# Conditioning matmul split: 2048 columns in the first stage, 4096 in pieces inside the mixer's units

### What does this kernel compute?

```
mod_p = jax.nn.silu(c_prompt) @ w_mod[l] + b_mod[l]
mod_s = jax.nn.silu(c_sample) @ w_mod[l] + b_mod[l]
shift1, scale1, gate1, shift2, scale2, gate2 = jnp.split(mod[:, None, :], 6, axis=-1)
u = x * (1.0 + scale1) + shift1
p = u @ w_in                          # 3584 columns, split between conv and recurrence
...                                   # short convolution | HGRN2 recurrence, joined as mix
x = _layer_norm(DEEPNORM_ALPHA * x + gate1 * (mix @ w_out), ln_g[0], ln_b[0])
u = x * (1.0 + scale2) + shift2
y_moe = _hier_moe(u, ...)             # 32 experts, 2 per token
x = _layer_norm(DEEPNORM_ALPHA * x + gate2 * y_moe, ln_g[1], ln_b[1])
```

### Which lines change?

The first stage keeps only the chunks 0 to 3 (columns 0 to 2047), and drops the store and the wait at its end. Columns 2048 to 6143 are cut into 16 pieces of MC = 256 columns, two in each of the mixer's units 0 to 7. Piece i is: one load of 1 MB into the single buffer `w_mod` and a small one of the bias (SP); eight matmuls over four 32-column groups (`mod_products`, PE); a copy from PSUM to SBUF (`part`, ACT); one matmul with `sel_q` that adds the groups (`mod_total`, PE); the bias (`mod_row`, DVE); a store of nine rows to `mod_scratch` (SP). The first piece of a unit has its products behind the v transposes in projection 3 and its sum behind the scores in projection 4; the second its products in projection 6, where nothing stood, and its sum behind the outputs in projection 0 of the next unit. `xs_rows` becomes the buffer of the small tiles, so the load of the samples' rows moves from the mixer's start to unit 9. To make room, WS goes from 4 to 3. Routing's part is replaced by nine loads that spread the finished rows from DRAM into `gate_p` and `gate_s`. The diff, cut:

```diff
+MC = 256
-WS = 4
+WS = 3
@@ modulation_phase
-                for c in range(NCHUNK):
-                    if c >= WR:
-                        sp.wait_ge(prod, c - WR + 1)
+                for c in range(NT_CH):
                     sp.dma_start(w_ring[:, c % WR], wv[:, :, c * 512:(c + 1) * 512]).then_inc(w_in[c % WR], 16)
...
-                sp.wait_ge(evac, NCHUNK - NT_CH)
-                sp.dma_start(scr["mod"], mod[:, :]).then_inc(mod_out, 16)
-                sp.wait_ge(mod_out, 16)
...
-                for c in range(NCHUNK):
+                for c in range(NT_CH):
                     chunk(c)
                     if c:
                         gather(c - 1)
-                gather(NCHUNK - 1)
+                gather(NT_CH - 1)
...
@@ mixer_phase, SP
+                def load_mod(i):
+                    at = 2 * D + i * MC
+                    if i:
+                        sp.wait_ge(mod_prod, i)
+                        sp.wait_ge(mod_in, 32 * i)
+                    sp.dma_start(w_mod[:, :, :], wmv[:, :, at:at + MC]).then_inc(mod_in, 16)
+                    if i >= 2:
+                        sp.wait_ge(mod_rows, i - 1)
+                    sp.dma_start(mod_b[:, i % 2, :], row_bcast(io["b_mod"][0, at:at + MC], 1 + DEC_B)).then_inc(mod_in, 16)
+                def store_mod(i):
+                    sp.wait_ge(mod_rows, i + 1)
+                    if i:
+                        sp.wait_ge(mod_out, 16 * i)
+                    sp.dma_start(scr["mod"][:, i * MC:(i + 1) * MC], mod_r).then_inc(mod_out, 16)
...
                     if u:
                         store_conv(u - 1)
+                        for i in mod_pieces(u - 1)[0:1]:
+                            store_mod(i)
+                    for i in mod_pieces(u)[0:1]:
+                        load_mod(i)
+                    if u == MOD_UNITS + 1:
+                        sp.wait_ge(mod_out, 16 * MOD_N)
+                        sp.dma_start(xs_rows[0:NSAMP, :], io["x_sample"].rearrange("b l d -> (b l) d")).then_inc(xs_in, 16)
...
                     if u:
                         store_rec(u - 1)
+                        for i in mod_pieces(u - 1)[1:2]:
+                            store_mod(i)
+                    for i in mod_pieces(u)[1:2]:
+                        load_mod(i)
@@ mixer_phase, ACT
+                def part(i):
+                    act.wait_ge(mod_prod, i + 1)
+                    if i:
+                        act.wait_ge(mod_sum, i)
+                    act.activation(mod_q, mod_bank(i)[:, 512:512 + MC], ACT.Copy).then_inc(mod_part, 1)
...
                     act.drain().then_inc(v_rdy, 1)
+                    for i in mod_pieces(u)[0:1]:
+                        part(i)
...
+                    for i in mod_pieces(u)[1:2]:
+                        part(i)
                     split_hi(n + 8)
@@ mixer_phase, PE
+                def mod_products(i):
+                    pe.wait_ge(mod_in, 32 * i + 32)
+                    pe.wait_ge(xT_free[i % 2], KT // 2 + i // 2 + 1)
+                    if i >= 2:
+                        pe.wait_ge(mod_rows, i - 1)
+                    for k in range(KT):
+                        g = 32 * (k % 4)
+                        last = pe.matmul(mod_bank(i)[g:g + 32, 512:512 + MC], cT[:, k, :], w_mod[:, k, :],
+                                         start=(k < 4), stop=(k >= KT - 4))
+                    last.then_inc(mod_prod, 1)
+                def mod_total(i):
+                    pe.wait_ge(mod_part, i + 1)
+                    pe.matmul(mod_bank(i)[0:1 + DEC_B, 512 + MC:512 + 2 * MC], sel_q[:, :], mod_q, start=True, stop=True).then_inc(mod_sum, 1)
...
-                    project(u, 0, (lambda: outputs(u - 1)) if u else None)
+                    project(u, 0, lambda: between_0(u))
...
-                    project(u, 3, lambda: v_transposes(u))
+                    project(u, 3, lambda: between_3(u))
                     first_scores(u)
-                    project(u, 4, lambda: mid_scores(u))
+                    project(u, 4, lambda: between_4(u))
                     last_scores(u)
                     project(u, 5)
-                    project(u, 6)
+                    project(u, 6, lambda: between_6(u))
@@ mixer_phase, DVE
+                def mod_row(i):
+                    dve.wait_ge(mod_sum, i + 1)
+                    dve.wait_ge(mod_in, 32 * i + 32)
+                    if i:
+                        dve.wait_ge(mod_out, 16 * i)
+                    dve.tensor_tensor(mod_r, mod_bank(i)[0:1 + DEC_B, 512 + MC:512 + 2 * MC], mod_b[:, i % 2, :], ALU.add).then_inc(mod_rows, 1)
...
                         scale_out(u - 1)
+                        for i in mod_pieces(u - 1)[1:2]:
+                            mod_row(i)
...
                     split_lo(n + 8)
+                    for i in mod_pieces(u)[0:1]:
+                        mod_row(i)
                     convolve(u)
@@ routing_phase: the loads of lines 1469 to 1473, the matmuls of 1534 to 1546,
@@ the bias of 1682 and the copies of 1496 and 1497 go; SP gets instead
+                sp.dma_start(keep["gate_p"][:, :], row_bcast(scr["mod"][0, 3 * D:4 * D], P)).then_inc(g2_in, 16)
+                for b in range(DEC_B):
+                    sp.dma_start(keep["gate_s"][b * DEC_L:(b + 1) * DEC_L, :],
+                                 row_bcast(scr["mod"][b + 1, 3 * D:4 * D], DEC_L)).then_inc(g2_in, 16)
```

More of the change, by code:

```diff
@@ L238, in gather @@
                     pe.wait_ge(quad, c + 1)
[L239 to L249, removed]
-                for c in range(NCHUNK):
+                    if c == 0:
+                        pe.wait_ge(cT_rdy, 2)
+                    for q in range(4):
+                        last = pe.matmul(ps_t[:, (4 * c + q) * NROW:(4 * c + q + 1) * NROW],
+                                         mod_q[:, c % 2, q * P:(q + 1) * P], sel_q[:, :], start=True, stop=True)
+                    last.then_inc(cT_ps, 1)
+                for c in range(NT_CH):
                     chunk(c)
@@ L290, in collect @@
                     if c >= 2:
[L291 to L294, removed]
+                        dve.wait_ge(cT_ps, c + 1)
                     dve.tensor_tensor(mod_q[:, c % 2, :], ps_m[c % 2][:, :], b_quad[:, c * 512:(c + 1) * 512], ALU.add).then_inc(quad, 1)
@@ L298, in _ @@
                     collect(c)
+                dve.wait_ge(cT_ps, 2 + NT_CH)
+                dve.tensor_copy(modT[:, 0:KT, :], ps_t[:, 0:KT * NROW].rearrange("p (k r) -> p k r", k=KT))
+                dve.tensor_scalar(modT[:, KT:2 * KT, :], ps_t[:, KT * NROW:2 * KT * NROW].rearrange("p (k r) -> p k r", k=KT),
+                                  1.0, None, ALU.add)
                 dve.wait_ge(small_in, 16 * (1 + CONV_W + HEADS))
@@ L312, in _ @@
                 dve.tensor_scalar(head_par[:, :, 1], head_par[:, :, 0], -1.0, 1.0, ALU.mult, ALU.add)
[L313 to L320, removed]
 def mixer_phase(nc, io, keep, scr, outs):
@@ L337, in mixer_phase @@
         sem = lambda name: ctx.enter_context(nc.semaphore(name))
-        xs_rows = sb("xs_rows", [NSAMP, D])
+        xs_rows = sb("xs_rows", [P, D])
+        w_mod = sb("w_mod", [P, KT, MC])
         u_f = sb("u_f", [P, 2, SP_TOK])
@@ L443, in slot_use, with mod_pieces, mod_bank @@
             return n // 2
+        MOD_N = 4 * D // MC
+        MOD_UNITS = MOD_N // 2
+        def mod_pieces(u):
+            return (2 * u, 2 * u + 1) if u < MOD_UNITS else ()
+        def mod_bank(i):
+            return pr[i % 2]
         with nc.Block() as block:
@@ L1533, in _ @@
                 pe.matmul(pm[1][:, 512:512 + n2], ones[:, :], mf[:, n1:n1 + n2], start=True, stop=True).then_inc(r_pe, 1)
-                for c in range(4):
-                    pe.wait_ge(wm_in[c % 2], 16 * (c // 2) + 16)
-                    for k in range(KT):
-                        last = pe.matmul(pg2[0:1 + DEC_B, c * 256:(c + 1) * 256], keep["cT"][:, k, 0:1 + DEC_B], wm[:, c % 2, k, :],
-                                         start=(k == 0), stop=(k == KT - 1))
-                    last.then_inc(g2_ps, 1)
-                pe.wait_ge(g2_sb, 1)
-                for i in range(4):
-                    dst, sel, n = (pm[0], keep["sel_p"], P) if i < 2 else (pm[1], keep["sel_s"], NSAMP)
-                    hf = i % 2
-                    last = pe.matmul(dst[0:n, hf * 512:(hf + 1) * 512], sel[:, :], gate2[:, hf * 512:(hf + 1) * 512],
-                                     start=True, stop=True)
-                last.then_inc(g2_ps, 1)
             @block.vector
```

70 lines of the change are left out of this document (36 added, 34 removed).

### Where does the old version spend its time?

The page is one execution under the profiler, slowest core; times in us unless marked ns, Lnnn a source line. Parts: engine busy times, 40 slices in busy tenths (PEclk is TensorE's granted clock), DMA queues, the critical chain, the costliest instruction groups (busy, mean ns, idle before and its releaser), DMA issues. The chain is left out here.

```text
span 1980.2 us, 28837 instructions
## 1 busy us (share of the span) xinstructions
PE 1778.9 (90%) x9032; PEld 1376.5 (70%) x9033; DVE 1119.5 (57%) x1715; ACT 613.0 (31%) x746; POOL 594.0 (30%) x685
## 2 busy tenths in 40 slices
PE   6699999999999999999689996349999999999674
PEld 2388888888888899999468885127666677666321
DVE  3366666666666766565577664504455333455198
ACT  0333333333332322222211110104456344455142
POOL 0011212222222222102144443443444333344155
PEclk7799999999999999999799997669999999999897
DMA  9733333333233231331664443728899865698495
GB/s 332 222 91 96 92 87 94 96 96 96 87 96 96 80 92 53 95 109 39 227 185 156 152 138 112 240 75 273 289 337 348 311 228 175 229 314 310 188 384 186
DMA packets 295019, 341.88 MB, mean 173 GB/s; under 512 B 18631, under 2 KB 244424, under 8 KB 292476
## 3 DMA queue, kind: packets, MB, share of 16 engines
q1 hardware_dynamic: 271820, 283.37, 44.4%
q0 software_dynamic: 18000, 55.87, 7.7%
q10 hardware_dynamic: 5106, 1.42, 0.4%
HBM read 276.08 MB, written 64.55 MB: 172 GB/s over the span
## 5 line engine op out<-in xcount | busy, mean ns | idle before, releaser
L1401 DVE TENSOR_TENSOR w_gu_lo<-w_gu_raw,w_gu_hi (+1 forms) x64 | 146.3, 2291 | 158.5 <-ACT w_gu_hi L1394 158.4
L626 POOL TENSOR_TENSOR o_r<-o_ms,neg_half 128x4 f32<-128x4 f32 (+1 forms) x16 | 16.8, 1051 | 639.3 <-DVEq L862 639.3
L826 DVE TENSOR_TENSOR w_lo<-w_raw,w_hi 128x1024 fp32r<-128x1024 f32 x112 | 140.5, 1258 | 108.1 <-ACT w_hi L524 104.4
L1911 PE MATMUL ph<-w_gu_hi,x_hi 128*128 (+1 forms) x408 | 179.3, 440 | 13.4 <-DVE hh L1873 10.9
L678 PE MATMUL pr<-ub_hi,w_hi 128*128 128x288 f32 (+1 forms) x672 | 188.5, 334 | 0.0
L678 PE MATMUL pr<-ub_hi,w_lo 128*128 128x288 f32 (+1 forms) x672 | 184.0, 328 | 0.0
L678 PE MATMUL pr<-ub_lo,w_hi 128*128 128x288 f32 (+1 forms) x672 | 183.6, 327 | 0.0
L678 PE MATMUL pr<-ua_hi,w_hi 128*128 128x512 f32 x448 | 182.1, 406 | 0.0
L1939 PE MATMUL py<-w_dn_w,hhT 128*128 x400 | 181.0, 595 | 0.4 <-issue 0.2
L678 PE MATMUL pr<-ua_lo,w_hi 128*128 128x512 f32 x448 | 177.1, 395 | 0.0
L678 PE MATMUL pr<-ua_hi,w_lo 128*128 128x512 f32 x448 | 177.0, 395 | 0.0
(11 more groups left out here) (338 smaller groups left out, 3468.9 us busy)
## 6 DMA issues: line engine op xcount, KB each, us to landing
w_raw<-in_w_in SPq DMA_DIRECT2D x112, 512.0 KB, 4.1
w_gu_raw<-in_w_e_gate SPq DMA_DIRECT2D x32, 1024.0 KB, 8.2
w_gu_raw<-in_w_e_up SPq DMA_DIRECT2D x32, 1024.0 KB, 12.1
w_dn_w<-in_w_e_down SPq DMA_DIRECT2D x32, 1024.0 KB, 9.8
w_ring<-in_w_mod SPq DMA_DIRECT2D x10, 2048.0 KB, 19.2
y_t<-y_scratch SPq DMA_DIRECT2D x16, 1024.0 KB, 7.2
x_cols<-in_x_prompt SPq DMA_DIRECT2D x32, 256.0 KB, 4.7
y_raw<-y_scratch SPq DMA_DIRECT2D x16, 512.0 KB, 4.8
```

The source lines that it names most:

```text
L626: pool.tensor_tensor(o_r[:, 0:c], o_ms[:, 0:c], keep["neg_half"][:, 0:c], ALU.pow).then_inc(o_rs, 1)
L826: dve.tensor_tensor(w_lo[:, n % WS], w_raw[:, n % WRAW], w_hi[:, n % WS].bitcast(F32), ALU.subtract).then_inc(lo_done, 1)
L1401: dve.tensor_tensor(w_slot(keep["gu_lo"], s, lo, hi), w_slot(keep["gu_raw"], r, lo, hi), w_slot(keep["gu_hi"], s, lo, hi).bitcast(F32), AL ...
L1911: last = pe.matmul(ph[:, :], x[:, half, k * P:(k + 1) * P], w_slot(w, s, k * GU, (k + 1) * GU), start=(k == 0 and m == 0), stop=(k == KT - ...
```

### How long did it take before?

| | us |
|---|---|
| median of 3 runs (range) | 1978.88 (1978.52 to 1980.69) |
| the profiled execution, its own time | 1982.93 |
| its span in the trace | 1980.2 |
| first stage: 0 to the first instruction of the mixer | 74.1 |
| mixer's start: to the first projection | 12.6 |
| mixer's units 0 to 7 | 407.8 |
| mixer's units 8 to 15 and its end | 463.5 |
| output projection | 269 |
| routing (to the first load of the experts' stage) | 84 |
| experts and combination | 669 |

### What was predicted before the run?

DMA (20 MB) was taken to bound the first stage and PE's instruction stream the units. Gains of 35.9 us and a PE cost of 29.6 gave -6.3: 1978.9 to 1972.6 us, with a range of 1964 to 1981.

### Did it help?

The kernel now needs 0.63% less time.

The changed kernel took 1966.19 us (median of 4 runs, 1962.92 to 1972.89) beside 1979.48 for the kernel before, a ratio of 0.9937 [0.9919, 0.9956]. That is 13.3 us, by four executions of each. Two more sets, on two chips and with six executions of the changed kernel each, gave 0.995 [0.9936, 0.9963] and 0.9952 [0.9937, 0.9966], 9.7 and 9.6 us. So the gain is about 10 us, where 6.3 were predicted. The profiled execution is the slowest of its four: 1972.89 us, a span of 1971.3, 1.6 us outside.

The account below looks back on a forecast made before the run.

Parts of the forecast that it names:

- 34.9 us for its end: First stage: with only chunks 0 to 3 left, the mixer starts at 39.2 us against 74.08, a gain of 34.9 us.
- 1.0 for x: Mixer's start: without the samples' rows ahead in the queue, the pieces of x come earlier, a gain of 1.0 us.
- The order at its end: First stage's end: sums of chunk 3, modT copies, heads' parameters, change of blocks, with the mixer starting at 38.9 to 39.7 us.
- Streaming of 0.87 us for the products: Mixer units 0 to 7, PE: a piece's products over 256 columns take half of the 1.74 us for 512, 0.87 us.
- The 0.25 us for a change of shape: Mixer units 0 to 7, PE: going in and out of another array shape costs 0.25 us per block, 8.0 us for 32.
- The 0.7 us for a plain break: Projection 6 of units 0 to 7: breaking into a projection costs 0.09 us each, 8 x 0.09 = 0.7 us.
- The first rival: Beside projections, change of shape costs nothing, small weight loads hide: cost 21.6, net -14.3, 1964.6 us; chance 0.15.
- the second: Products in the units: 256 columns stay at 1.74 us, bound by fixed cost per record: net +7.6, 1986.5 us; chance 0.08.
- Costed at nothing: Units 0 to 7: new SP, ACT and DVE work and WS = 3 fit the slacks and cost PE nothing.
- The third rival: Units 0 to 7: PE waits for work costed at nothing, 0.5 us per piece, 8 us: net +1.7, 1980.6; chance 0.10.
- the fourth: First stage's end: x_cols and w_raw land 3 us late, gain 32.9, net -3.3, 1975.6 us; chance 0.07.
- Gain nothing: Routing: removing the part saves 0 us, because the block waits for POOL's last list write anyway.

### Why was the prediction right?

**First stage.** Predicted 34.9 us for its end and 1.0 for x, 35.9 together. In the profiled executions the mixer starts 35.4 us earlier (38.69 against 74.08 in the earlier trace rows; 39.2 was forecast), and the first projection follows after 11.78 us instead of 12.58, 0.8: 36.2. The order at its end was as predicted. What was a little off is the overlap of the parameters with the second modT copy. Its start varies more than its working: the eleven profiled executions with the new first stage reached the mixer at 35.2 to 38.7 us.

**The pieces.** Streaming of 0.87 us for the products was right; half of the products took away half of it. The 0.25 us for a change of shape, taken from the sample units' block, is the term that was a little too small. For sums it is 0.27, by the run that took the shape away from the sums alone; for products the rows show 0.33 for going in and out. Over a unit's four blocks it is 0.29 each (3.77 less 2.61 of streaming, by four), 9.3 us in all instead of 8.0. The 0.7 us for a plain break paid for a part of that by luck, because such a break costs next to nothing. Transposes in an unbroken row at the full clock, from the run with 22 more of them, show it:

```profile
47.39 0.60 PE L686 MATMUL pr<-ident,x_cols 128*128 128x128 f32 x4
47.83 0.60 PE L872 MATMUL pa<-ident 128*128 128x128 f32 x4
```

Four take 0.44 us from start to start, so the 0.36 and the late step of 0.32 in the earlier trace rows are their own 0.44, the usual 0.23 and 0.01 more: the 0.09 was the transposes' own time, read as a price. A unit was forecast with 29.6/8 = 3.70 us and took 3.77. That a change of shape costs something fits the Trainium skill ("TensorEngine Tiling (Array Packing)", Key Properties: a change of tiling mode drains the engine). The runs agree with the 0.27 us that went away with the sums' shape; for the products the shape is argued and not shown, and the draining itself stands in no row. The first rival (no price for the shape) and the second (256 columns cost as 512) fall with this.

**What the forecast lacked in the mixer.** The first projection at the lower clock: 1.5, 1.5 and 0.3 us in the three executions of the changed kernel, beside 0.6 and 0 in the two of before, so 0.8 us of difference in the mean. I had taken the first projection's length from the kernel before without asking what PE does ahead of it there, or whether it is the same in each execution.

**Costed at nothing.** SP's order, `part`, the additions and WS = 3 make PE wait nowhere, by PE's list of waits and the run with WS = 3 alone. The third rival falls. So does the fourth: the mixer began at 38.7 us, PE transposing x and ACT splitting w_in from then on.

**Routing.** "Gain nothing" was wrong by 1.05 us. The step that failed is that POOL's list writes were taken as a fixed cover: their length depends on when DVE's splits begin. Undoing the removal gave 1.0 us back, and so did a delay on DVE without it, so it is phase and no property of the removed part.

**The sum.** -36.2 + 31.0 - 1.1 = -6.3 between the first two profiled executions, the forecast's own number, of 8.9 us by which their spans differ. That it is the same number is luck: 0.3 more gained, 1.4 more paid and 1.1 not foreseen in routing cancel. The means of the table above give -37.0 + 30.9 - 1.06 = -7.2. The times say -10. The rest lies in the output projection and the experts, whose code is the same; whether the change moves them, by the addresses of the buffers or the phase of transfers, or whether it is spread, stays open. The time, 1966.2, is in the lower half of the range, and nearer to the first rival's 1964.6 than to the forecast, though that rival's mechanism didn't happen: the total alone would have told the wrong story.

### What carries over to other kernels?

Work moved from a stage that waits for DMA into one that PE fills pays only the difference between what it frees there and what it costs here, and here it paid for each change of array shape beside its streaming: give a small matmul the shape of its neighbours, by zero columns if need be, or set matmuls of one shape side by side. Move only what the old place could not hide: the 1024 columns in routing cost nothing there but a shift of phase of 1.0 us, and 7.6 us in the mixer. And when a stage in front is emptied, look at how PE enters the next one, in more than one execution.

### What did the runs show of the hardware?

The granted clock in the first execution of the changed kernel was 0.63 from 38.7 to 50.47 us, a mean of the two levels of 1.2 and 2.4 GHz, while PE was busy 7.2 of 11.8 us; the projection's steps of 0.43 us are those of the lower level and 0.23 those of the higher. Microsecond by microsecond it was 0.50 until 47, 1.00 from 48 to 50, 0.50 again from 51 to 54 and 1.00 behind that; PE was busy 0.94 of the three microseconds from 47 to 50, ahead of the fall, and without a hole from 51 on, ahead of the rise. In the second execution it was 0.50 from the mixer's start to 52 us. With 22 more transposes it was 0.77 from the mixer's start to the first projection, and the first projection ran at the higher level.

The change of shape costs 0.10 us on the step into a sum and 0.20 on the two behind it (0.32, 0.53 and 0.34 us for 128*9; 0.22, 0.25 and 0.42 for the same sum at 128*128), 0.30 by these rows and 0.27 by the unit's period. Between 128*9 and 128*32 nothing shows: the joined sum and products take 1.39 us from the first start (318.84) to the projection's (320.23), for 1.305 of streaming, and joining them saved the whole 0.27 of a block.

A list write of POOL that begins during a DVE split (two float32 inputs, 2.24 us) ends 0.9 us behind the end of that split: begun at 1264.11, 0.22 us into it, it took 2.91 us instead of 0.96. One that began 0.02 us ahead of it took its 0.96. The Trainium skill, "SBUF — State Buffer", Who interferes with whom, says that a DVE instruction with two SBUF inputs contends with a GpSimd instruction that reads SBUF. The delayed writes agree, with these numbers; that a list write reads SBUF while it is held up stands in no row. The splits were not held up: the four of them took 8.90 us in both kernels, also where a write had begun 0.02 us ahead of the first.
